# Loading the gate weights and the first piece of x without a cast, a square-root table loaded in tile 13, and a last tile in three pieces

## The chip, the cores and the metric

The kernel runs on the 8 cores of one Trainium2 chip. Each core computes one of the 8 batch elements with the same program; no core talks to another. The metric is the device time in microseconds (us) of the slowest core, the median over the runs shown.

## What is computed

One decoder layer: a single input projection of x (2048 tokens by 2048 columns per core), a forgetting-attention group of 8 heads, a Mamba-2 state-space group of 8 groups, an output projection of both and a LayerNorm of the residual. Cut to what the change touches:

```python
def hybrid_mixer(x, w_in, b_forget, ..., dt_bias, a_log, ..., w_out):
    proj = x @ w_in                                   # (b, l, D_PROJ)
    q, k, v, f_logit, z_att, z_ssd, xbc, dt_raw = jnp.split(proj, ...)
    log_f = log_sigmoid(f_logit + b_forget)           # forget gates, 8 columns
    att = fox_attention(q, k, v, log_f) * silu(z_att)
    dt = softplus(dt_raw + dt_bias)                   # 32 columns
    y = ssd_chunked(xs, dt, -exp(a_log), Bm, Cm) ...
    return concatenate([att, y]) @ w_out

x = layer_norm(alpha * x + h, ln_g, ln_b)             # (x-mu) * rsqrt(var+eps) * g + b
```

The 8 forget columns and the 32 dt columns of w_in are packed together as the gate weights, 64 columns wide, called fdt in the kernel.

## The kernel before, in words

**Data.** x comes transposed as xT, cut into 4 quarters q of 512 tokens and each quarter into 4 pieces j of 512 rows of the 2048 columns; a piece (q, j) is 1 MB of float32 in HBM and lies in SBUF as bf16, 128 partitions by 2048 elements, in the tile xq. The weights come as slabs of the same size (1 MB of float32, 2048 bf16 elements per partition): for each of 8 groups the slabs k, xs0, q, xs1, B, C and tok0 to tok3. The gate weights are half a slab (tile fdtw). All of these are loaded by GpSimd (POOL), whose DMA casts float32 to bf16 on the way (`slab_load`, line 620, and `x_load`, line 630). The list `stream` (line 634) gives the first 23 loads in order: fdt, (0,0), (0,1), k, (0,2), (0,3), xs0, q, xs1, the four pieces of quarter 1, B, C, and so on.

**Units.** The projection is cut into units of 16 matmuls of 512 columns (`unit_fm`, line 679, and `unit_tok`, line 694). A unit takes one slab and one quarter of x; it issues four matmuls for each of the four pieces of x, and each such four is an operation of its own that waits for its piece. There are 32 steps s (8 groups i by 4 quarters q) of some ten units each, and beside them run the attention of the step before (`attention`, line 873) and the state-space part (`ssd`, line 947). The gates of a quarter pass through `prologue_quarter` (line 705) and `prologue_tables` (line 730), which write the cumulated gates to HBM (tensors growd and arowd); from there SyncE (SP) reads them back, broadcast over the partitions, as gbc and rowb, 256 KB each. SP also writes the results att and yn to the HBM tensor mixd, and transposes xsf and BT through DMA.

**What sets the order.** The kernel is written as a list of operations with an engine, a modelled duration, a priority and the buffers they read and write. `schedule` (line 131) plays a model of the five engines and of the two DMA queues (those that POOL and SP issue) once on the host, taking on each engine the ready operation of the lowest priority number; the order that comes out is the order in which `emit` (line 209) writes each engine's instructions, with the semaphore waits that the buffers demand. So the order of all five engines is fixed by modelled times, and an edit of one load can move instructions anywhere behind it. Each engine works through its list in order: an instruction that waits holds up all behind it.

**The output part.** After step 31 come 16 tiles of 128 tokens (from line 1126): 96 matmuls each, in four banks of 512 columns; VectorE (DVE) adds the residual and takes statistics per bank. w_out is loaded into SBUF that x and the slabs give up, by POOL (tiles wo) and by SP (from a bf16 copy). For tiles 0 to 14 the inverse root is a power on POOL. For tile 15 it is a square root on ScalarE (ACT, line 1160) and a reciprocal on DVE, and the normalisation goes in four pieces of 512 columns, each by two SCALAR_TENSOR_TENSOR (gain lng, then offset lnb) and a store of its own. A square root of a constant stands at line 1125 with the priority of tile 12; it reads the constants alone, so the planner finds it ready at once.

## Time and profile before

| | |
|---|---|
| time, median of 3 runs | 1692.46 us (1691.54 to 1693.3) |
| the profiled execution's own time | 1690.16 us |
| its span on the slowest core (core 0) | 1688.6 us |
| spans of cores 0 to 7 | 1688.6, 1677.9, 1677.4, 1686.4, 1685.1, 1676.4, 1684.0, 1677.0 us |
| TensorE (PE) busy on core 0 | 1642.1 us, 97% |
| DVE, ACT, POOL busy | 1130.3, 852.0, 875.5 us |

The time is that of one execution from outside; the span reaches from the first to the last instruction of one core, here 1.6 us less. The profile is of one execution, and its own time lies 2.3 us under the median of the three runs. In the rows further down, PE is the matmul, PEld its weight load, POOL is GpSimd, SPq is SyncE's issue of DMAs. "L600" is line 600 of the kernel, a helper that records every plain DMA; "out<-in" names the tiles.

### The profile page before, as it was taken

The page shows a single profiled execution, that of the slowest core. Times are in us where ns is not written, and L with a number is a line of the kernel's source. Part 1 is how long each engine was busy: PE and PEld are TensorE (multiplying, and loading weights), DVE is VectorE, ACT ScalarE, POOL GpSimd, SP SyncE. Part 2 cuts the span into 40 slices and gives each one's busy share as a digit, 9 for nine tenths or more (in the row PEclk, how much of TensorE's full clock was granted, in tenths as well). Part 3 has the DMA queues.
Part 4 walks back from the last instruction along what each step waited for, and adds up shares of the span by engine and source line. Part 5 has one row for each costly group of instructions (what it writes and reads, how often), then busy time and mean ns, then how long its engine had stood idle before and what let it go on. Part 6 is the DMA issues. An engine that isn't in the chain of part 4 may idle for free.

```text
span 1688.6 us, 31896 instructions; the slowest of 8 cores (1676.4 to 1688.6 us)
## 1 busy us (share of the span) xinstructions
PE 1642.1 (97%) x9108; PEld 803.3 (48%) x9108; DVE 1130.3 (67%) x2341; ACT 852.0 (50%) x1977; POOL 875.5 (52%) x1379
## 2 busy tenths in 40 slices
PE   6999799999999999999999999999999999999997
PEld 2454354455455455455554454455444544444443
DVE  2577577676876877688767876876767766444444
ACT  2767566565666567666656666666666610000000
POOL 3266455564765677467646755665656523222221
PEclk9999899999999999999999999999999999999999
DMA  9965856785458345644662464239564676444431
GB/s 152 153 88 84 142 69 85 97 120 105 110 98 145 76 95 103 119 89 90 124 84 75 90 119 78 59 77 148 124 120 98 193 199 191 137 137 137 138 94 75
DMA packets 180538, 190.55 MB, mean 113 GB/s; under 512 B 118828, under 2 KB 137004, under 8 KB 175980
## 3 DMA queue, kind: packets, MB, share of 16 engines
q1 hardware_dynamic: 164060, 125.32, 32.9%
q0 software_dynamic: 16304, 63.18, 24.1%
q8 instruction: 76, 1.25, 0.3%
q14 instruction: 98, 0.80, 0.2%
HBM read 198.74 MB, written 39.85 MB: 141 GB/s over the span
## 4 chain that ended last, share of the span: by engine, by line
PE 91%; DMA 6%; DVE 1%; issue 1%; ACT 1%; POOL 0%; DVEq 0%; SPq 0%; ACTq 0%; POOLq 0%
PE bank L539 91%; DMA xq<-xT 2%; DMA mixd<-yn 1%; DMA rowb<-arowd 1%; DMA slab<-wpack 1%; DVE acc L572 0%; POOL xq L600 0%; DVE xt L572 0%; ACT L550 0%; PE bank L815 0%; POOL slab L600 0%; ACT ptmp L550 0%; ACT acc L550 0%; DVE BT L572 0%; POOL t L561 0%
## 5 line engine op out<-in xcount | busy, mean ns | idle before, releaser
L539 PE MATMUL bank<-xq,slab 128*128 128x512 bf16 x3072 | 729.6, 381 | 3.2 <-DMA slab<-wpack 2.3
L539 PE MATMUL bank<-slab,xq 128*128 128x512 bf16 x2048 | 483.5, 380 | 0.0
L539 PEld LDWEIGHTS bank<-xq,slab 128*128 128x128 bf16 x3072 | 294.8, 98 | 315.5 <-issue 12.7
L572 DVE SCALAR_TENSOR_TENSOR acc<-u,cst,acc 128x512 f32<-128x512 f32 x384 | 323.2, 844 | 85.2 <-ACT acc L550 58.0
L539 PEld LDWEIGHTS bank<-slab,xq 128*128 128x128 bf16 x2048 | 197.4, 98 | 208.8 <-issue 1.9
L550 ACT ACTIVATE dec<-rowb,nb 128x128 bf16<-128x128 f32 x512 | 202.8, 397 | 32.6 <-PE bank L539 21.7
L550 ACT ACT_TABLE_LOAD x16 | 20.5, 1283 | 317.4 <-DVE mv L1155 310.6
L550 ACT ACTIVATE P<-bank,boff 128x512 bf16<-128x512 f32 x192 | 131.2, 684 | 76.1 <-PE bank L539 74.5
L539 PE MATMUL bank<-wo,mTa 128*128 128x512 bf16 x704 | 163.7, 379 | 0.0
L572 DVE SCALAR_TENSOR_TENSOR xt<-xt,bank 128x512 f32<-128x512 f32 x64 | 43.9, 686 | 141.2 <-PE bank L539 140.9
L561 POOL TENSOR_TENSOR xdd<-xtok,dtde 128x256 bf16<-128x256 bf16 x120 | 85.6, 714 | 86.5 <-PE bank L539 65.5
L561 POOL TENSOR_TENSOR t<-t,xd 128x256 f32<-128x256 f32 x128 | 107.6, 841 | 42.9 <-DVE t L561 31.9
L539 PE MATMUL bank<-V,P 128*128 128x129 bf16 x1088 | 114.0, 221 | 8.6 <-DVE oa L561 8.6
L539 PE MATMUL bank<-slab,mTb 128*128 128x512 bf16 x512 | 121.7, 379 | 0.0
L550 ACT ACTIVATE u<-bank 128x512 f32<-128x512 f32 x128 | 76.2, 595 | 86.6 <-PE bank L539 86.0
L539 PEld LDWEIGHTS bank<-V,P 128*128 128x128 bf16 x1088 | 86.1, 98 | 67.6 <-issue 10.6
L539 PE MATMUL bank<-qT,kT 128*128 128x512 bf16 (+1 forms) x320 | 111.8, 349 | 3.8 <-ACT qT L550 3.8
L973 POOL TENSOR_SCALAR_AFFINE_SELECT rowb<-rowb 128x512 f32<-128x512 f32 x128 | 93.9, 735 | 36.7 <-DMA rowb<-arowd 36.4
L539 PEld LDWEIGHTS bank<-wo,mTa 128*128 128x128 bf16 x704 | 68.7, 98 | 81.6
L561 POOL TENSOR_TENSOR ss<-ss,cst 128x1 f32<-128x1 f32 x128 | 87.7, 685 | 33.4 <-DVE ss L567 29.2
L561 POOL TENSOR_TENSOR xd<-xtok,cst 128x256 f32<-128x256 bf16 x128 | 91.7, 716 | 25.6 <-ACT xd L550 22.5
L561 POOL TENSOR_TENSOR t<-t,gz 128x256 f32<-128x256 f32 x128 | 99.2, 775 | 10.0 <-DVE gz L572 2.3
(109 smaller groups left out, 2190.5 us busy)
## 6 DMA issues: line engine op xcount, KB each, us to landing
slab<-wpack POOLq DMA_DIRECT2D x80, 512.0 KB, 8.5
rowb<-arowd SPq DMA_DIRECT2D x128, 256.0 KB, 4.4
xt<-x_tok SPq DMA_DIRECT2D x16, 1024.0 KB, 5.0
out<-xt SPq DMA_DIRECT2D x15, 1024.0 KB, 3.9
xq<-xT POOLq DMA_DIRECT2D x16, 512.0 KB, 25.7
gbc<-growd SPq DMA_DIRECT2D x32, 256.0 KB, 4.8
mixd<-yn SPq DMA_DIRECT2D x128, 64.0 KB, 2.4
wo<-w_out POOLq DMA_DIRECT2D x11, 512.0 KB, 9.6
```

Source lines behind the costliest of these rows:

```text
L539: fns.append(lambda e, o=o, a=a, b=b, s=s, t=t: e.matmul(o, a, b, start=s, stop=t))
L550: return p.op("act", [lambda e: e.activation(out=o, in_=i, func=func, scale=scale, **kw)], dur, reads, writes, prio, tail=0.1)
L561: return p.op(eng, [lambda e: e.tensor_tensor(out=o, in0=a, in1=b, op=op)], dur, reads, writes, prio)
L572: return p.op("dve", [lambda e: e.scalar_tensor_tensor(out=o, in0=a, scalar=s, in1=b, op0=op0, op1=op1)], dve_us(n, nptr) + (0.12 if nptr ...
L973: p.op("pool", [lambda e, rb=rb: e.affine_select(v4(rb[:, :]), v4(rb[:, :]), [[0, 4], [1, 128]], ALU.is_ge, fill(e, -1e30), base=0, channe ...
```

## The change

Three edits. First, SP loads the gate weights and the piece (0,0) of x as float32 into two areas (sf over the gbc tiles, sx over the rowb and dec tiles, none of them in use so early), the piece in two halves, and ACT and DVE cast them in six parts of 512 columns. POOL's list loses its first two loads, so (0,1) is its first. The load of the constants cst, the first of SP's list before, now stands behind the three new loads; idn and rst wait for the cast of the fourth part instead of the piece. Second, the square root of a constant moves behind the statistics of tile 13, in the text and by a buffer that it reads. Third, the last tile's normalisation is cut into 1024, 704 and 320 columns instead of four times 512.

```diff
-    DMA("sp", [(cst[:, :], cpack[:, 0:200])], "cst", [], [b_cst], 0, 102400)
+    DMA("sp", [(cst[:, :], cpack[:, 0:200])], "cst", [], [b_cst], -2000, 102400)
...
-    stream = ["fdt", (0, 0), (0, 1), "k", (0, 2), (0, 3), "xs0", "q", "xs1", (1, 0), (1, 1), (1, 2), (1, 3), "B", "C",
+
+    sf = at(GBC_OFF, [128, 1024], F32, "sf")
+    sx = at(ROWB_OFF, [128, 2048], F32, "sx")
+    sfb = [b for _, b in GBC]
+    sxb = [b for _, b in ROWB + DEC]
+    DMA("sp", [(sf[:, :], wpack[:, 0:1024])], "sf", [], sfb, -3000, 1 << 19)
+    for h in range(2):
+        DMA("sp", [(sx[:, h * 1024:(h + 1) * 1024], xT[0, 0, :, h * 1024:(h + 1) * 1024])], "sx%d" % h, [],
+            [b_sx[h]] + (sxb if h == 0 else []), -2999 + h, 1 << 19)
+    for h in range(2):
+        e = ("act", "dve")[h]
+        CPY(e, fdtw[:, h * 512:(h + 1) * 512], sf[:, h * 512:(h + 1) * 512], 512, sfb, [b_fdt[h]], -500)
+    for n in range(4):
+        e = ("act", "dve")[n % 2]
+        CPY(e, xq[0][:, n, :], sx[:, n * 512:(n + 1) * 512], 512, [b_sx[n // 2]] + sxb, [b_x00[n]], -499 + n)
+    stream = [(0, 1), "k", (0, 2), (0, 3), "xs0", "q", "xs1", (1, 0), (1, 1), (1, 2), (1, 3), "B", "C",
               "tok0", "tok1", "tok2", "tok3", (2, 0), (2, 1), (2, 2), (2, 3)]
...
-    DMA("sp", [(idn[:, :], cpack[:, 200:456])], "idn", [b_xq[0][0]], [b_idn], 0, 131072)
+    DMA("sp", [(idn[:, :], cpack[:, 200:456])], "idn", [b_x00[3]], [b_idn], 0, 131072)
...
+    def xpiece(q, j):
+        return b_x00 if (q, j) == (0, 0) else [b_xq[q][j]]
...
-                [bs, b_xq[q][j]], [bkb[bk]], 1e6 + t + 0.2 * j)
+                bs + xpiece(q, j), [bkb[bk]], 1e6 + t + 0.2 * j)
...
-    ACT(mv[:, 0, 3:4], cc("prm", 4, 5), AF.Sqrt, 1, [b_cst], [b_mv[0]], base + 12 * TILE, bias=cc("prm", 4, 5), nptr=1)
...
-            for j in range(4):
-                js = slice(j * 512, (j + 1) * 512)
+            for j, (ca, cb_) in enumerate(((0, 1024), (1024, 1728), (1728, 2048))):
+                js = slice(ca, cb_)
...
+        if t == 13:
+            ACT(mv[:, 0, 3:4], cc("prm", 4, 5), AF.Sqrt, 1, [b_cst, b_st[1]], [b_mv[0]], tb + 22, bias=cc("prm", 4, 5), nptr=1)
```

**How instructions move.** Behind the first loads the planner's modelled times differ, and each engine's order differs in hundreds of places. Three places matter here.

PE, its first instructions, before (xq_43 is quarter 0 of x, slab_47 to slab_49 are the slabs k, xs0 and q):

```order
L539 MATMUL bank<-xq_43,fdtw_151 64x512 x8
L539 MATMUL bank<-xq_43,slab_47 128x512 x8
L539 MATMUL bank<-xq_43,fdtw_151 64x512 x4
L539 MATMUL bank<-xq_43,slab_47 128x512 x4
L539 MATMUL bank<-xq_43,fdtw_151 64x512 x4
```

and after the change:

```order
L544 MATMUL bank<-xq_43,fdtw_151 64x512 x12
L544 MATMUL bank<-xq_43,slab_47 128x512 x8
L544 MATMUL bank<-xq_43,fdtw_151 64x512 x4
L544 MATMUL bank<-xq_43,slab_47 128x512 x8
L544 MATMUL bank<-xq_43,slab_48 128x512 x16
```

The first 12 matmuls now take the gate weights with pieces (0,0), (0,1) and (0,2), where 8 did so before slab k came in; the sum of the work is the same.

SP in step 29, the stretch around the transpose of BT, before:

```order
L600 DMA rowb_99<-arowd 128x1x512
L600 DMA mixd<-yn_117 128x256
L598 DMA_TRANSPOSE btok_88<-BT_82 128x4x128
L600 DMA rowb_97<-arowd 128x1x512
L600 DMA mixd<-yn_118 128x256
L600 DMA gbc_121<-growd 128x1x512
```

and after:

```order
L605 DMA rowb_99<-arowd 128x1x512
L603 DMA_TRANSPOSE btok_88<-BT_82 128x4x128
L605 DMA mixd<-yn_117 128x256
L605 DMA rowb_97<-arowd 128x1x512
L605 DMA mixd<-yn_118 128x256
L605 DMA gbc_121<-growd 128x1x512
```

The transpose and the store of yn_117 have changed places; rowb_97 stands behind both in either version.

DVE in the same stretch, before (T_122 and T_123 are score tiles of the attention):

```order
L561 TENSOR_TENSOR T_122<-bank,gbc_121 128x512
L561 TENSOR_TENSOR t_66_108<-bank,ea_139 128x256
L572 SCALAR_TENSOR_TENSOR yn_117<-t_65_107,ss_115,normw_119 128x256
L561 TENSOR_TENSOR t_66_108<-bank,t_66_108 128x256
L572 SCALAR_TENSOR_TENSOR acc_62<-u_59,cst_63,acc_62 128x512
L561 TENSOR_TENSOR T_123<-bank,gbc_121 128x384
L572 SCALAR_TENSOR_TENSOR BT_82<-u_58,acc_61 128x512
```

and after:

```order
L566 TENSOR_TENSOR T_122<-bank,gbc_121 128x512
L577 SCALAR_TENSOR_TENSOR BT_82<-u_58,acc_61 128x512
L572 TENSOR_SCALAR ss_115<-ss_115 128x1
L566 TENSOR_TENSOR carry_110<-bank,carry_110 128x256
L566 TENSOR_TENSOR t_66_108<-bank,ea_139 128x256
L577 SCALAR_TENSOR_TENSOR acc_62<-u_59,cst_63,acc_62 128x512
L577 SCALAR_TENSOR_TENSOR yn_117<-t_65_107,ss_115,normw_119 128x256
```

BT_82, which the transpose reads, now stands directly behind T_122 instead of five instructions later.

## Rows read from the trace of the kernel before

**Rows 1.** The page: busy time by engine on core 0.
```profile
PE 1642.1 (97%) x9108; PEld 803.3 (48%) x9108; DVE 1130.3 (67%) x2341; ACT 852.0 (50%) x1977; POOL 875.5 (52%) x1379
```

**Rows 2.** Waits of PE on core 0: us in total, times, longest.
```profile
PE bank L539 <- DMA xq<-xT: 13.5, 5, 10.5
PE bank L539 <- DVE oa L561: 8.6, 1, 8.6
PE bank L539 <- ACT qT L550: 3.8, 1, 3.8
```

**Rows 3.** Chain that ended last, core 0, first 50 us: start, us, what.
```profile
8.00 41.10 DMA xq<-xT
```

**Rows 4.** Timeline of core 0, start: start, us, engine, operation, [idle before].
```profile
1.54 0.75 POOL L600 DMA_DIRECT2D fdtw<-wpack  x1 [0.84 <-POOLq L400]
...
10.51 1.89 PE L539 MATMUL bank<-xq,fdtw 128*64 128x512 bf16 x4 [10.51 <-DMA xq<-xT]
...
26.52 0.77 ACT L550 ACTIVATE ptmp<-bank,pr,cst 64x512 f32<-64x512 f32 x1 [19.64 <-PE bank L539]
...
35.85 0.69 DVE L579 COPY tokt<-bank 128x512 f32<-128x512 f32 x1 [1.22 <-PE bank L744]
```

**Rows 5.** Stretches of core 0: us, PE, PEld, DVE, ACT, POOL; PEclk, DMA share, GB/s.
```profile
2.00:3.00 1.00, 0.00 (x0) 0.00 (x0) 0.00 (x0) 0.00 (x0) 1.00 (x3) 1.00 0.45 105
...
4.00:5.00 1.00, 0.00 (x0) 0.00 (x0) 0.00 (x0) 1.00 (x1) 1.00 (x3) 1.00 0.70 113
...
10.00:20.00 10.00, 6.45 (x15) 2.12 (x16) 0.23 (x1) 0.00 (x0) 3.91 (x8) 1.00 1.01 168
...
1370.00:1450.00 80.00, 80.00 (x374) 36.30 (x372) 42.00 (x50) 0.00 (x0) 21.72 (x8) 1.00 0.63 194
```

**Rows 6.** Timeline of core 0, tiles 14 and 15: DVE and ACT.
```profile
1660.59 2.29 DVE L561 TENSOR_TENSOR xt<-xt,lng 128x2048 f32<-128x2048 f32 x1
...
1678.53 0.26 DVE L1155 BATCH_NORM_AGGREGATE mv<-st 128x2 f32<-128x24 f32 x1
1678.88 1.28 ACT L550 ACT_TABLE_LOAD   x1 [310.55 <-DVE mv L1155]
1680.17 0.29 ACT L550 ACTIVATE mv<-mv,cst 128x1 f32<-128x1 f32 x1
...
1680.84 1.42 DVE L572 SCALAR_TENSOR_TENSOR xt<-xt,mv,lng 128x512 f32<-128x512 f32 x2
...
1684.83 1.41 DVE L572 SCALAR_TENSOR_TENSOR xt<-xt,mv,lnb 128x512 f32<-128x512 f32 x2
```

**Rows 7.** Stretches of core 0, the last stores.
```profile
1684.50:1685.00 0.50, 0.00 (x0) 0.00 (x0) 0.50 (x2) 0.00 (x0) 0.00 (x0) 0.50 1.00 385
...
1687.50:1688.00 0.50, 0.00 (x0) 0.00 (x0) 0.00 (x0) 0.00 (x0) 0.00 (x0) 0.50 0.74 287
```

**Rows 8.** Timeline of core 0, step 29: DVE, then SP, then POOL.
```profile
1247.20 0.68 DVE L561 TENSOR_TENSOR T<-bank,gbc 128x512 f32<-128x512 f32 x1
...
1250.82 0.68 DVE L572 SCALAR_TENSOR_TENSOR BT<-u,acc 128x512 bf16<-128x512 f32 x1
...
1252.90 0.54 SPq L600 DMA_DIRECT2D rowb<-arowd  x1
...
1251.65 0.63 POOL L600 DMA_DIRECT2D wo<-w_out  x1 [1.40 <-PE bank L539]
...
1269.10 0.63 POOL L973 TENSOR_SCALAR_AFFINE_SELECT rowb<-rowb 128x512 f32<-128x512 f32 x1 [6.75 <-DMA rowb<-arowd]
```

**Rows 9.** The stretch behind it: one row of core 0, two of core 3.
```profile
1270.00:1280.00 10.00, 8.40 (x45) 4.01 (x46) 8.26 (x19) 6.58 (x16) 6.92 (x13) 0.83 0.15 33
...
1260.00:1270.00 10.00, 9.36 (x53) 4.38 (x50) 3.41 (x9) 3.46 (x9) 3.65 (x10) 1.00 1.07 217
1270.00:1280.00 10.00, 9.39 (x56) 4.66 (x57) 9.88 (x22) 7.32 (x18) 7.55 (x11) 1.00 0.23 57
```

**Rows 10.** Spans of the cores: the second slowest.
```profile
core 3: 1686.4 us, clock 0.994
```

More of the change, by code:

```diff
@@ L469, in build_program @@
     HAL = [(alloc([128, 4], F32, "hal"), Buf("hal%d" % i)) for i in range(4)]
+    ROWB_OFF = cur[0]
     ROWB = ring(3, [128, 512], F32, "rowb")
     DEC = ring(2, [128, 512], BF16, "dec")
+    assert cur[0] - ROWB_OFF == 8192
     CB = ring(2, [128, 128], BF16, "cb")
@@ L480, in build_program @@
     NW = ring(1, [128, 256], F32, "normw")
+    GBC_OFF = cur[0]
     GBC = ring(2, [128, 512], F32, "gbc")
@@ L507, in build_program @@
     fdtw = alloc([128, 1024], BF16, "fdtw")
-    b_fdt = Buf("fdt")
+    b_fdt = [Buf("fdt%d" % h) for h in range(2)]
+    b_sx = [Buf("sx%d" % h) for h in range(2)]
+    b_x00 = [Buf("x00_%d" % n) for n in range(4)]
     tokt = alloc([128, 4, 128], F32, "tokt")
@@ L518, in build_program @@
     late_bufs += b_tab
-    pro_bufs = b_pt + [b_tokt, b_tmp2, b_rst, b_fdt, b_idn]
+    pro_bufs = b_pt + b_fdt + [b_tokt, b_tmp2, b_rst, b_idn]
     assert cur[0] - poff >= 3 * 4096
@@ L620, in slab_load @@
     def slab_load(name, prio, gate=()):
-        if name == "fdt":
-            DMA("pool", [(fdtw[:, :], wpack[:, 0:1024])], "fdtw", [], [b_fdt], prio, 1 << 19)
-        else:
-            s = slot_of(*name)
-            o = woffs[name]
-            DMA("pool", [(slots[s][:, :], wpack[:, o:o + 2048])], "slot%d" % s, list(gate), [b_slot[s]], prio,
-                1 << 20, 300.0 if prio < -990 or name[1] > 1 else 230.0, after=pro_bufs if s >= NSLOT else ())
-            where[name] = s
+        s = slot_of(*name)
+        o = woffs[name]
+        DMA("pool", [(slots[s][:, :], wpack[:, o:o + 2048])], "slot%d" % s, list(gate), [b_slot[s]], prio,
+            1 << 20, 300.0 if prio < -990 or name[1] > 1 else 230.0, after=pro_bufs if s >= NSLOT else ())
+        where[name] = s
     def x_load(q, j, prio, gate=()):
@@ L642, in build_program @@
             slab_load((it, 0), n - 1000)
-    DMA("sp", [(idn[:, :], cpack[:, 200:456])], "idn", [b_xq[0][0]], [b_idn], 0, 131072)
-    DMA("sp", [(rst[:, :], cpack[0:64, coffs["rst"][0]:coffs["rst"][0] + 512])], "rst", [b_xq[0][0]], [b_rst], 0, 131072)
+    DMA("sp", [(idn[:, :], cpack[:, 200:456])], "idn", [b_x00[3]], [b_idn], 0, 131072)
+    DMA("sp", [(rst[:, :], cpack[0:64, coffs["rst"][0]:coffs["rst"][0] + 512])], "rst", [b_x00[3]], [b_rst], 0, 131072)
     CPY("dve", idb[:, :], idn[:, 0:128], 128, [b_idn], [b_idb], 0)
@@ L685, in unit_fm @@
         else:
-            W, sl, bs = 128, slots[where[name]], b_slot[where[name]]
+            W, sl, bs = 128, slots[where[name]], [b_slot[where[name]]]
         sv = sl[:, :].rearrange("p (k w) -> p k w", w=W)
@@ L701, in unit_tok @@
                   j == 3 and k == 3, 512, False) for k in range(4)],
-                [b_slot[s], b_xq[q][j]], [bkb[bk]], 1e6 + t + 0.2 * j)
+                [b_slot[s]] + xpiece(q, j), [bkb[bk]], 1e6 + t + 0.2 * j)
         return bk
@@ L1112, in load_mix @@
         ma, mb, bm = mtr[t % 3]
-        first = [pro_bufs + [b_xq[0][0]], conv_bufs, conv_bufs][t] if t < 3 else []
+        first = [pro_bufs + b_x00, conv_bufs, conv_bufs][t] if t < 3 else []
         ts = slice(t * 128, (t + 1) * 128)
@@ L1171, in build_program @@
         else:
-            bq = [Buf("rq%d" % j) for j in range(4)]
-            for j in range(4):
-                js = slice(j * 512, (j + 1) * 512)
+            bq = [Buf("rq%d" % j) for j in range(3)]
+            for j, (ca, cb_) in enumerate(((0, 1024), (1024, 1728), (1728, 2048))):
+                js = slice(ca, cb_)
                 rj = r[:, js]
-                STT(rj, rj, mv[:, k, 0:1], lng[:, js], ALU.subtract, ALU.mult, 512, [br, b_mv[k], b_ln], [bq[j]],
+                STT(rj, rj, mv[:, k, 0:1], lng[:, js], ALU.subtract, ALU.mult, cb_ - ca, [br, b_mv[k], b_ln], [bq[j]],
                     tb + 22 + 0.1 * j, 1)
-                STT(rj, rj, mv[:, k, 2:3], lnb[:, js], ALU.mult, ALU.add, 512, [b_mv[k], b_ln], [bq[j]],
+                STT(rj, rj, mv[:, k, 2:3], lnb[:, js], ALU.mult, ALU.add, cb_ - ca, [b_mv[k], b_ln], [bq[j]],
                     tb + 22 + 0.1 * j, 1)
```

4 lines of the change are left out of this document (1 added, 3 removed).

## The prediction, made before the changed kernel ran

> **What bounds the kernel now.** I first read the busy times: PE is busy for 1642.1 of 1688.6 us, 97% [rows 1]. The rest, some 46 us, is what an edit off PE can touch. The view of PE's waits says where most of it lies [rows 2]: 13.5 us in the first 50 us, waiting for pieces of x; one wait of 8.6 us for DVE's oa; and one of 3.8 us for ACT's qT. Behind PE's last matmul stands the last tile's normalisation and store. The chain of waits for the first 50 us is one entry: from 8.0 to 49.1 us it is DMA of x [rows 3]. So the start on core 0 is a stream of transfers, PE eats what arrives, and only at 49.2 us does PE's own work take over. An edit at the start is worth what it moves the end of that stream, not what it moves the first matmul. At the end everything is serial, so whatever goes there is gained in full.
>
> **The start.** The change takes half a megabyte (gate weights) and one megabyte ((0,0)) of source out of POOL's stream and puts them on SP's. The bytes read from HBM stay the same, those written to SBUF for these two double. Does the wider write cost more? In the stretch 10 to 20 us, all casting loads, 168 GB/s are written, so 336 GB/s read, at a share of 1.01 [rows 5]. In the stretch 1370 to 1450, float32 and bf16 moved as they are, 194 GB/s at a share of 0.63, which is 308 at full share [rows 5]. Per byte read the two are within a tenth of each other, so 1.5 MB costs about 4.5 us of the 16 engines either way (4.9 by the second rate), and the stream as a whole gets no shorter by the missing cast.
>
> What remains is that the stream begins sooner. POOL's first load is issued at 1.54 us and takes 0.75 us to issue [rows 4]; DMA's share is 0.45 in 2 to 3 us and 0.70 in 4 to 5 us, and at or above 1 on average from 10 us on [rows 5]. SP's transfers can fill those holes: 0.55 + 0.30 = 0.85 us. Bounds: nothing at all if the holes stay, at best the holes plus the 0.75 us of POOL's first issue, 1.6 us. I take **0.85 us**, since the holes are what the row shows.
>
> The Trainium skill ("DMA: Bandwidth & Descriptors", section "Issuing engines are not separate DMA queues") speaks against this edit: transfers started by different engines run on the same 16 DMA engines and interleave, so a second issuer saves only the sequencer's time. By that rule the start gives nothing, and the sum below would be 1.4 us instead of 2.25. The trace agrees as to the full share from 10 us on; the holes before it are what the rule leaves out.
>
> The first matmul, at 10.5 us [rows 4], may come sooner or later. The piece's two halves now share the engines with (0,1) and k of POOL's queue, and a cast stands behind them. A cast of 512 columns has no row from SBUF; the copy of 512 columns from a bank takes 0.69 us on DVE [rows 4]. Six casts, three on each engine, are 2.1 us each; but behind the landing of the last half only one counts, some 0.8 us with its hand-over. It is covered: before, PE waits again and again for data until 49 us, and ACT has nothing to do but short set-up until 26.5 us, having waited 19.6 us for PE [rows 4]. If PE starts at 13 instead of 10.5 us it has more pieces lying ready and takes 12 matmuls in a row. Were the cover gone, the cost would be up to those 2.5 us. Moving cst behind three loads on SP, and a wait of idn and rst for the cast of the fourth part, delays DVE's and ACT's set-up, whose first user comes at 26.5 us; at nothing. The areas sf and sx lie in tiles that are first filled after the first gates have been computed, later than that; at nothing.
>
> **The table load.** At the end ACT loads the square root's table: DVE's aggregate ends at 1678.79, the load runs from 1678.88 to 1680.16, the square root starts at 1680.17 [rows 6]. With the table loaded in tile 13 the square root starts right behind the aggregate, and the whole **1.28 us** go. ACT has been idle for 310 us there [rows 6], so the earlier load costs nothing, nothing else on ACT displaces the table, and the new buffer wait (tile 15's statistics behind a square root some tiles earlier) has more than a tile of room. The early load and square root at the start go too; ACT was idle there.
>
> The Trainium skill ("ScalarE: Activation LUTs", section "What ACT_TABLE_LOAD costs") gives 1283 ns for the load, and about 1380 ns of drain on top for a switch. The rows show the first and not the second: 1.29 us lie between the load's start and the square root's. By the page the sum would be 1.4 us larger.
>
> **Three pieces.** DVE's pairs of 512 columns come every (1684.83 - 1680.84) / 3 = 1.33 us, 0.665 us each; one instruction over 2048 columns takes 2.29 us [rows 6]. So a column costs (2.29 - 0.665) / 1536 = 1.06 ns and an instruction 0.12 us besides. Six instead of eight save 0.25 us on DVE. But the stores pay it back. 1 MB leaves at 385 GB/s [rows 7], 2.7 us in all. Before, the first half goes out while DVE works, and the last byte at about 1687.9 (0.74 of the stretch from 1687.5), 7.0 us behind the start of DVE's first piece; the second half's 1.4 us of bytes then began at 1686.5, 0.9 us after its first piece was ready at 1685.6 [rows 6, 7]. After, the order is 1024, 704 (gain), 1024, 704 (offset), 320, 320, and the first store can't be issued before 1.21 + 0.87 + 1.21 = 3.3 us; the same 0.9 us later bytes flow, and 2.7 us of them end at 6.9. Gain **0.1 us**; bounds -0.2 (larger store late) and +0.5 (0.25 on DVE and a quarter of a store's bytes fewer in the last one).
>
> **Sum.** 0.85 + 1.28 + 0.1 = 2.25 us less, with everything between as it was. The profiled execution took 1690.16 us by its own time (span 1688.6), so it would be 1687.9; the median of the runs is 2.3 us above that execution, and from it I get **1690.2 us**. A measurement of this kernel can tell a change from none at about 0.2%, 3.4 us, so this case counts as the same.
>
> **The middle.** Everything between 50 and 1650 us gets a new order on all engines. PE's work there is the same, so only waits can change, and those come from transfers. Here lie both larger rivals.
>
> **Rival B, a stall goes.** In step 29 SP issues rowb at 1252.90, behind the transpose of BT, and POOL's loads of w_out start at 1251.65; rowb takes so long behind four of those that POOL waits 6.75 us for it until 1269.10 [rows 8], and PE then waits 3.8 us for ACT's qT [rows 2] and then runs at a granted clock of 0.83 for 10 us [rows 9], another 1.7: 5.5 us. In the new order BT stands directly behind T_122, so at 1247.9 instead of 1250.82 [rows 8], and SP reaches rowb some 2.5 us sooner, ahead of the first large load. If that stall goes, core 0 falls to 1688.6 - 5.5 = 1683.1, but core 3, at 1686.4 [rows 10], lost only 1.25 us of PE there (0.64 + 0.61) [rows 9] and is then last with 1685.1. That gives 3.5 us more, 5.75 in all: **1686.7 us**, down to 1684 if other stalls ease too. For it: the order shown. Against it: gbc and the next rowb still stand behind the large loads, and all late cores must gain.
>
> **Rival C, a stall comes.** The same mechanism on the other side: a store of yn or a rowb load that the new order puts behind POOL's loads on a late core, at a place where DVE has no slack. Its price is between the two stalls of this trace, 5.5 and 8.6 us [rows 2], say 7: 1692.46 - 2.25 + 7 = **1697.2 us**. It decides from 2.25 + 3.4 = 5.6 us of new waiting on. The old order has two such places on core 0 [rows 2]; any new order draws again.
>
> **Rival D, the start gives nothing**, by the shared engines (the skill's rule above stands beside it): 1.4 us less, **1691.1 us**; with PE's first matmul late and uncovered, up to 1692.5.
>
> **Rival E, the change doesn't do what it says**: the table is loaded again in tile 15. Then 0.95 us less, **1691.5 us**.
>
> **Chances.** Forecast 0.38, B 0.33, C 0.17, D 0.10, E 0.02. Of the forecast's 0.38 some 0.05 fall beyond 3.4 us (a start at its upper bound). C is beyond 0.2% slower in 0.10 of its 0.17. Faster: 0.33 + 0.05, and 0.02 of C's small cases reversed by luck elsewhere, 0.40. Slower: 0.10. Same: 0.50. The range leaves out B's lowest and C's highest, about 0.1 each: 1684 to 1696.5.
>
> **What would show it.** Right: the chain's DMA entry ends near 48.2 us instead of 49.1; DMA's share near 1 from 2 us on; no table load between the last aggregate and the square root, and one in tile 13; the last byte 6.9 us behind DVE's first piece; PE's wait of some 8.6 us for DVE's oa still there. B shows as POOL not waiting for rowb in step 29 and cores 0, 3, 4, 6 nearer to the others. C shows as a new wait of PE of over 5 us on the slowest core. I am wrong if the slowest core's PE waits between 50 and 1650 us differ by more than 3 us from before in sum, or if the stream of x ends later than 49.1.

## The result, and the profile after

The changed kernel took 1680.58 us, median of 5 runs (1675.15 to 1972.43), beside 1693.3 us for the kernel before (5 runs, 1691.54 to 1697.65). The ratio to the kernel before is 0.9915, 95% interval 0.9894 to 0.9935: about 14 us less, where 2.25 us were forecast, and below the range. In some runs of this study cores ran at a much lower clock; those runs are in the medians, and in no ratio and no mean below.

The kernel's time is that of its slowest core, the worst of eight. A steadier number is the **mean core**: the mean span of the eight cores, over all runs in which no core's mean clock was under 0.985. The profiled execution after took 1675.15 us by its own time, with a span of 1673.6 us on core 1; its mean core is 1670.1 us, that of the profile before 1681.6.

The page of after, busy time and the granted clock in 40 slices, answers to [rows 1]:

```profile
PE 1635.6 (98%) x9108; PEld 801.4 (48%) x9108; DVE 1135.5 (68%) x2342; ACT 849.6 (51%) x1979; POOL 883.6 (53%) x1377
...
PEclk9999999999999999999999999999999999999999
```

PE's waits on core 1 of after (total, times, longest) answer to [rows 2]:

```profile
PE bank L544 <- ACT xq L582: 15.9, 1, 15.9
PE bank L544 <- DMA xq<-xT: 2.9, 1, 2.9
PE bank L544 <- ACT P L555: 1.6, 1, 1.6
```

The two entries for x make 18.8 us and slabs add 1.1, where 13.5 us of x and 2.3 us of slabs stood before. The 8.6 us for DVE's oa and the 3.8 us for ACT's qT have no successor, on this core or on any other: between 150 and 1650 us the longest single wait of any core is 2.4 us. Core 0 of before had a third wait of this size, at 331.9 us, which [rows 2] does not list; it is gone too. (oa is the attention's sum, which DVE adds up from a bank. cb and dec belong to the state-space part: cb is copied by DVE from a bank, dec is made from rowb and multiplied by cb.)

```profile
PE bank L539 <- DVE cb L579: 3.8, 1, 3.8
```

**Where the time went.** PE's idle time is the length of a stretch less PE's busy time. The clock's share is PE's busy time times one less the granted clock, taken in stretches of 1 us, since a low clock costs nothing while PE stands. Both are averaged over the eight cores.

| stretch, us | before: idle, clock | after: idle, clock | difference |
|---|---|---|---|
| 0 to 50 | 16.9, 0.0 | 18.4, 0.8 | +2.3 |
| 50 to 150 | 1.9, 0.0 | 2.1, 0.2 | +0.4 |
| **150 to 250** | **9.1, 2.2** | **2.2, 0.2** | **-8.9** |
| 250 to 1250 | 3.3, 0.4 | 2.7, 0.2 | -0.8 |
| 1250 to 1350 | 1.7, 0.5 | 0.8, 0.0 | -1.4 |
| last aggregate to the end | 9.86 | 8.64 | -1.2 |

The table's first line misleads. Idle time at the start is not all lost time, because PE's first matmuls took longer, whether it began early or late: four of them take 1.89 us at 10.5 us in before (core 0, [rows 4]), eight take 3.59 us at 15.9 us in after (core 1), and later four take 1.05 us, though the granted clock of all these stretches reads 1.00. A later one of before, core 0:

```profile
25.37 1.05 PE L539 MATMUL bank<-xq,fdtw 128*64 128x512 bf16 x4
```

What tells the start's worth is when PE reaches the same work. It begins the gate unit of quarter 1 (16 matmuls with fdtw) at 52.5 us before and at 52.4 us after, mean of eight cores. With -0.1 us in the place of the first line the sum is -12.0, and the mean cores differ by -11.5. Three quarters of that lie in one place. These are rows of before, core 0: first the timeline, DVE and PE.

```profile
199.37 0.48 DVE L572 SCALAR_TENSOR_TENSOR yn<-t,ss,normw 128x256 bf16<-128x256 f32 x1 [11.21 <-DMA mixd<-yn]
...
200.34 0.38 PE L539 MATMUL bank<-V,P 128*128 128x129 bf16 x2 [8.64 <-DVE oa L561]
```

Then its stretches (PE, PEld, DVE, ACT, POOL; granted clock, DMA share, GB/s):

```profile
190.00:195.00 5.00, 1.70 (x8) 0.58 (x6) 0.00 (x0) 1.31 (x4) 0.63 (x1) 1.00 1.01 175
195.00:200.00 5.00, 0.00 (x0) 0.00 (x0) 0.63 (x2) 0.00 (x0) 1.74 (x3) 0.60 0.94 166
200.00:205.00 5.00, 4.66 (x16) 2.15 (x17) 4.56 (x11) 1.73 (x4) 0.00 (x0) 0.50 0.99 157
205.00:210.00 5.00, 5.00 (x27) 2.38 (x26) 1.68 (x3) 3.68 (x8) 0.72 (x2) 0.88 1.11 187
```

DVE wants to write yn into a buffer whose last store was issued at 175.86; the slowest store of that stretch took 23.4 us to land, beside POOL's slab loads. DVE stands for 11.2 us, PE for 8.6, and when PE comes back it runs at a granted clock of 0.50, its lower level of 1.2 GHz, and then at 0.88. That costs core 0 half of 4.66 us and 0.12 of 5.00, 2.9 us in all. Here are the same stretches of after, core 1:

```profile
190.00:195.00 5.00, 5.00 (x31) 2.55 (x30) 3.65 (x8) 4.44 (x11) 2.28 (x6) 1.00 0.99 125
195.00:200.00 5.00, 5.00 (x30) 2.51 (x29) 5.00 (x12) 3.38 (x8) 2.17 (x4) 1.00 1.05 211
200.00:205.00 5.00, 5.00 (x30) 2.51 (x29) 2.71 (x6) 2.90 (x6) 0.00 (x0) 1.00 1.01 151
```

DMA is as full as before, PE has no hole, and the clock stays. The store of yn that was late before (issued near 176 us) lands after 12.9 to 17.6 us on the eight cores, where it took 14.2 to 25.0.

**The start**, timeline of core 1 of after, answers to [rows 4]:

```profile
1.52 0.89 SPq L605 DMA_DIRECT2D sx<-xT  x2
1.55 0.75 POOL L605 DMA_DIRECT2D xq<-xT  x1 [0.84 <-POOLq L400]
...
6.05 1.28 ACT L582 ACT_TABLE_LOAD   x1 [6.05 <-DMA sf<-wpack]
...
8.90 0.62 ACT L582 CAST xq<-sx 128x512 bf16<-128x512 f32 x1 [0.94 <-DMA sx<-xT]
...
15.03 0.62 ACT L582 CAST xq<-sx 128x512 bf16<-128x512 f32 x1 [5.51 <-DMA sx<-xT]
...
15.91 1.46 PE L544 MATMUL bank<-xq,fdtw 128*64 128x512 bf16 x3 [15.91 <-ACT xq L582]
```

and its stretches answer to [rows 5]:

```profile
2.00:3.00 1.00, 0.00 (x0) 0.00 (x0) 0.00 (x0) 0.00 (x0) 1.00 (x3) 1.00 0.65 111
4.00:5.00 1.00, 0.00 (x0) 0.00 (x0) 0.00 (x0) 0.00 (x0) 1.00 (x3) 1.00 0.99 258
```

The holes in DMA's share are largely filled (0.65 and 0.99 for 0.45 and 0.70). But the second half of the piece that PE needs first is there only at 15.0 us, and PE begins at 15.9 (14.2 to 16.3 on the eight cores) instead of 10.5 (10.4 to 12.4). The chain of waits of core 0 of after still has one DMA entry, which ends at 48.9 (49.1 in [rows 3]):

```profile
7.08 41.85 DMA xq<-xT
```

**The end**, timeline of core 1 of after, tile 13 and then tile 15, answers to [rows 6]:

```profile
1623.25 1.28 ACT L555 ACT_TABLE_LOAD   x1 [270.31 <-DVE st L1169]
...
1664.71 0.26 DVE L1172 BATCH_NORM_AGGREGATE mv<-st 128x2 f32<-128x24 f32 x1
1665.07 0.29 ACT L555 ACTIVATE mv<-mv,cst 128x1 f32<-128x1 f32 x1 [40.23 <-DVE mv L1172]
...
1665.74 2.15 DVE L577 SCALAR_TENSOR_TENSOR xt<-xt,mv,lng 128x1024 f32<-128x1024 f32 x2
```

and the last stretch with bytes to [rows 7]:

```profile
1672.00:1673.00 1.00, 0.00 (x0) 0.00 (x0) 0.00 (x0) 0.00 (x0) 0.00 (x0) 0.50 0.67 246
```

From the aggregate's end to the square root are 0.10 us now, 1.38 before: the load's 1.28 are gone in full. From the square root to the end are 8.53 us (1673.6 - 1665.07), 8.43 before (1688.6 - 1680.17). The last byte leaves at about 1672.67 (0.67 of that stretch), 6.93 us behind DVE's first piece, as forecast; the span ends 0.93 us after it, where it was 0.73.

### The profile page after: what moved, and what is told of

It is laid out like the page before. It is cut to its first block, busy times and chain, and to the rows that moved or that the text cites. A ratio compares the mean times of both kernels' runs of the same rounds, so it can differ in the third digit from the quotient of the medians.

```text
span 1673.6 us, 31910 instructions; the slowest of 8 cores (1664.3 to 1673.6 us)
## 1 busy us (share of the span) xinstructions
PE 1635.6 (98%) x9108; PEld 801.4 (48%) x9108; DVE 1135.5 (68%) x2342; ACT 849.6 (51%) x1979; POOL 883.6 (53%) x1377
## 4 chain that ended last, share of the span: by engine, by line
PE 92%; DMA 4%; issue 1%; DVE 1%; ACT 1%; SPq 0%; POOL 0%; another core or an unknown queue 0%; DVEq 0%; ACTq 0%; POOLq 0%
PE bank L544 91%; DMA mixd<-att 1%; DMA xq<-xT 1%; DMA rowb<-arowd 1%; DMA mixd<-yn 1%; DMA xtok<-xsf 0%; SPq L603 0%; DVE xt L577 0%; PE bank L833 0%; ACT L555 0%; SPq L605 0%; PE bank L762 0%; ACT u L555 0%; ACT dec L555 0%; DVE acc L577 0%
## 5 line engine op out<-in xcount | busy, mean ns | idle before, releaser
L577 DVE SCALAR_TENSOR_TENSOR acc<-u,cst,acc 128x512 f32<-128x512 f32 x384 | 328.1, 857 | 51.5 <-ACT acc L555 38.8
L555 ACT ACTIVATE dec<-rowb,nb 128x128 bf16<-128x128 f32 x512 | 202.2, 397 | 28.1 <-PE bank L544 16.2
L566 POOL TENSOR_TENSOR t<-t,xd 128x256 f32<-128x256 f32 x128 | 104.2, 814 | 39.3 <-DVE t L566 33.0
L991 POOL TENSOR_SCALAR_AFFINE_SELECT rowb<-rowb 128x512 f32<-128x512 f32 x128 | 101.5, 795 | 32.3 <-DMA rowb<-arowd 26.2
L566 POOL TENSOR_TENSOR t<-t,gz 128x256 f32<-128x256 f32 x128 | 103.5, 809 | 6.7
```

Source lines behind the costliest of these rows:

```text
L555: return p.op("act", [lambda e: e.activation(out=o, in_=i, func=func, scale=scale, **kw)], dur, reads, writes, prio, tail=0.1)
L566: return p.op(eng, [lambda e: e.tensor_tensor(out=o, in0=a, in1=b, op=op)], dur, reads, writes, prio)
L577: return p.op("dve", [lambda e: e.scalar_tensor_tensor(out=o, in0=a, scalar=s, in1=b, op0=op0, op1=op1)], dve_us(n, nptr) + (0.12 if nptr ...
L991: p.op("pool", [lambda e, rb=rb: e.affine_select(v4(rb[:, :]), v4(rb[:, :]), [[0, 4], [1, 128]], ALU.is_ge, fill(e, -1e30), base=0, channe ...
```

## Experiments

The mean core is given less that of the kernel before, which ran beside it on the same chip; the standard error of such a difference is 0.4 to 1.1 us. The runs e and r stood beside one such base, h1 to h4 beside a second, h5 to h8 beside a third, and i1 to i4 beside a fourth. In the table, "idle, clock" is for 150 to 250 us, mean of eight cores of the profiled execution, the clock counted as above.

| run | ratio to before, interval | mean core less before's, us | idle, clock |
|---|---|---|---|
| r_after | 0.9909 [0.9887, 0.9932] | -13.5 | 1.5, 0.0 |
| e1_tail | 1.0004 [0.9979, 1.0030] | -1.1 | 8.9, 2.1 (without cores 0 and 1, whose clock was low up to there) |
| e3_newstart_oldorder | 0.9985 [0.9973, 0.9997] | -1.7 | 8.8, 2.0 |
| e4_oldstart_neworder | 0.9926 [0.9905, 0.9946] | -12.1 | 2.4, 0.4 |
| h1_old | 0.9951 [0.9933, 0.9970] | -4.5 | 7.4, 2.6 |
| h2_new | 0.9907 [0.9883, 0.9931] | -12.9 | 1.7, 0.4 |
| h3_new_then_old | 0.9898 [0.9880, 0.9916] | -14.0 | 2.5, 0.4 |
| h4_old_then_new | 0.9980 [0.9964, 0.9997] | +1.0 | 7.6, 2.0 |
| h5_old_yn3 | 0.9976 [0.9964, 0.9987] | -1.6 | 9.6, 3.4 |
| h6_one_load | 0.9941 [0.9918, 0.9964] | -7.0 | 6.7, 1.8 |
| h7_draw_few | 0.9940 [0.9918, 0.9961] | -9.6 | 4.0, 0.8 |
| h8_draw_many | 0.9933 [0.9907, 0.9959] | -9.2 | 4.4, 1.6 |
| i4_old_again | 0.9940 [0.9920, 0.9959] | -5.6 | 8.3, 2.2 |
| i1_loads_late | 0.9955 [0.9937, 0.9972] | -7.8 | 7.0, 2.4 |
| i2_loads_late_yn3 | 0.9916 [0.9898, 0.9934] | -10.7 | 4.5, 1.0 |
| i3_new_load_early | 0.9897 [0.9875, 0.9919] | -14.5 | 1.5, 0.0 |

### Which part of the change: tail, start or order

The planner can be told modelled times for the first loads, so that the order of all five engines comes out as another kernel's, whatever the loads really are. In e1_tail the change's end is put into the kernel before (its second and third edit), and nothing else moves. In e3_newstart_oldorder the start is the changed kernel's and the order the old one; in e4_oldstart_neworder it is the reverse. All three have the new end. One thing of the start goes with the order: SP's load of cst is its first again in e3, so that the halves of the piece come later there (casts at 12.5 and 18.3 us on core 0) and PE begins at 18.1 to 19.9 us. The edit of e4:

```diff
         dma_free = {"pool": 0.0, "sp": 0.0}
+        free.update({"sp": 1.5})
+        dma_free.update({"sp": 9.738})
...
+            if o.at is not None:
+                o.fin = o.at
...
-            DMA("pool", [(fdtw[:, :], wpack[:, 0:1024])], "fdtw", [], [b_fdt], prio, 1 << 19)
+            DMA("pool", [(fdtw[:, :], wpack[:, 0:1024])], "fdtw", [], [b_fdt], prio, 0, issue=0.0).at = 8.76
```

**e1_tail.** 

> Theory O (the order of the middle, which the planner drew anew, carries the gain) and theory S (the new start itself does, by shifting the transfers in time) agree here: the old start and the old order with the new tail alone gain what the tail's rows give, 1.3 to 1.5 us, so 1690.5 to 1692.5 us against 1693.3, ratio 0.9992. The wait of PE for DVE's oa of some 8 us stays on most cores. If the tail alone gained 5 us or more, both would fall.

**e3_newstart_oldorder.** 

> New start and new tail, but the planner is given the old modelled times for the two loads, so that all five engines keep the old order behind the first instructions. Theory O: 1690 to 1695 us (tail 1.4 less, start 0 to 3 more), PE's wait of about 8 us for DVE's oa and the stall of step 29 on cores 0, 3, 4, 6 are still there. Theory S: 1679 to 1683 us as the changed kernel, and the wait for oa is gone.

**e4_oldstart_neworder.** 

> Old start (POOL loads with the cast) and new tail, but the planner is given the new modelled times, so that all engines have the changed kernel's order. Theory O: 1677 to 1681 us, as the changed kernel or up to 3 us faster where the new start costs something, and no wait of PE for oa. Theory S: 1690 to 1692 us with the wait for oa.

**r_after**, the changed kernel once more. 

> The changed kernel itself once more on this chip, as the fourth corner of start by order: both theories say 1679 to 1682 us.

Measured in mean cores: the end gives 1.1 us (from the last aggregate to the end of the span, 9.86 us became 8.60 on the mean core, 1.26). The new order gives 11.0 (e4 less e1, standard error 0.5). The new start gives 0.6 in the old order (e3 less e1, 0.4) and 1.4 in the new one (r_after less e4, 0.9). 1.1 + 11.0 + 1.4 = 13.5, which is r_after. PE begins in e3 some 8 us later than in e1, and the mean core is no longer for it: it reaches the gate unit of quarter 1 at 51.1 us, where cores 2 to 7 of e1 reach it at 51.9. The end alone is not visible in the ratio, 1.0004, because the slowest of eight cores varies by more. PE's longest wait between 150 and 250 us shows what separates the old order from the new. First e1_tail, core 0:

```profile
PE bank L539 <- DVE oa L561: 8.5, 1, 8.5
```

then e3_newstart_oldorder, core 0:

```profile
PE bank L549 <- DVE cb L589: 7.2, 1, 7.2
```

and e4_oldstart_neworder, core 0:

```profile
PE bank L544 <- POOL xdd L566: 1.1, 1, 1.1
```

Of the expectations, e4's came true in the time (1678.35 us, median) and in the wait. e3's came true in the waits, and in the time but for the start, which was to cost 0 to 3 us and gave 0.6. e1's gain of the end, 1.3 to 1.5 us, came as 1.1 on the mean core. r_after was put at 1679 to 1682 us, and the runs in its ratio took 1672.0 to 1679.8. So the gain is the order; the start that made the order change is worth about 1 us by itself, and no single pair here tells it from nothing.

### Which part of the order

The planner is run twice on the same operations, and the two orders are joined: up to a planned time of 300 us the one, behind it the other. From here on, transposes by DMA (for xtok, btok and mT) are replaced by plain DMAs of the same bytes; no such transpose lies between 160 and 204 us of before, where the stall is (the expectation of h1 says 150 to 250 us, but core 0 has some from 229 us on). The kernel then leaves the transposing out. h1_old is the base.

```diff
+    head = [i for i in a if ta[i] < CUT]
+    seen = set(head)
+    p.order = head + [i for i in b if i not in seen]
...
-                fns.append(lambda e, o=o, a=a: e.dma_start_transpose(out=o, in_=a))
+                fns.append(lambda e, o=o, a=a: e.dma_start(out=o, in_=a.rearrange("p (c d) -> p c d", d=128)))
```

**h1_old.** 

> Old start, new tail, old order on every engine. Left out here and in the next three runs: the transposes that DMA does for xtok, btok and mT, each replaced by a plain DMA of the same bytes with the same waits. No transpose lies in the stretch of the early stall (150 to 250 us), so PE should again wait 3.5 to 10 us for DVE oa or cb there on every core, and this run is the base of the next three. The plain transfers may shift the whole by some us, expected ratio to the kernel before 0.99 to 1.00.

**h2_new.** 

> As the run before, but with the changed kernel's order on every engine. The order theory: 10 to 13 us less than the old-order run with plain transfers, no PE wait of over 3 us between 150 and 250 us. If the gain came from where the transposes stand, it is under 4 us here.

**h3_new_then_old.** 

> Operations that the planner starts before 300 us in the changed kernel's order, all later ones in the old order, plain transfers. Theory 1 (the gain lies in the one stall between 150 and 250 us): that stall is gone, 7 to 10 us less than the all-old run. Rival (the gain is spread over the whole order, or lies in step 29): 0 to 4 us less.

**h4_old_then_new.** 

> The reverse: old order up to 300 us of planned time, the changed kernel's order behind it, plain transfers. Theory 1: the stall between 150 and 250 us stays on every core, 2 to 4 us less than the all-old run, from the wait for qT near step 29. Rival (spread or step 29): 8 to 12 us less.

The plain transfers alone give 3.4 us (h1 less e1), and with them the wait for qT near step 29 is gone on all cores even in the old order. PE waits 2.2 to 8.2 us for oa or cb in the stall of h1, on one core less than the 3.5 expected. The whole new order then gives 8.4 us (standard error 0.8), which misses the 10 to 13 expected and is far from the rival's 4. Its first 300 us alone give 9.5, in the upper part of what was expected: idle and clock between 150 and 250 us fall from 10.0 us (7.4 + 2.6) to 2.9, and the two profiled executions differ by 7.0 us (h1's is 2.3 us better than its mean). Theory 1 holds for the place, and the new order behind 300 us is worth nothing with plain transfers. h4_old_then_new missed both expectations: it is 5.5 us slower than h1. It keeps the stall, and from 250 to 350 us, at the joint of the two orders, it has 3.5 us of idle and 2.1 us of clock that h1 (0.2 and 0.0) has not. PE's waits of h4 on its slowest core 3, the whole run: three waits of which the largest is the stall and the other two lie at the joint.

```profile
PE bank L546 <- DVE cb L586: 11.1, 3, 8.5
```

### Which instruction holds the stall

h5_old_yn3 takes the reason for DVE's wait away, with a third buffer for yn, and leaves each engine's order alone. h6_one_load moves one load of POOL's (slot 10). h7 and h8 change one belief of the planner and take whatever order comes.

```diff
-            yn, byn = YN[k2]
+            yn, byn = yn3[len(y_ops) % 3], YN[k2][1]
...
+    p.order.remove(1014)
+    p.order.insert(p.order.index(1152) + 1, 1014)
...
-            "xq%d_%d" % (q, j), list(gate), [b_xq[q][j]], prio, 1 << 20, 300.0 if q < 2 else 230.0)
+            "xq%d_%d" % (q, j), list(gate), [b_xq[q][j]], prio, 1 << 20, 340.0 if q < 2 else 230.0)
```

**h5_old_yn3.** 

> All old order, plain transfers, but three yn buffers instead of two, so that DVE's yn no longer waits for the store of the one before last. Theory 2 (the stall moves on to the next transfer that is late, a load of rowb, as on the cores where the store came in time): no DVE wait for mixd<-yn, PE waits 5 to 9 us for DVE cb near 220 us instead, within 2 us of the all-old run with two buffers (1680.4). Rival (the late store alone): 5 to 8 us less, no PE wait of over 3 us between 150 and 250 us.

Measured: no DVE wait for a store, and PE waits 5.0 to 9.5 us for DVE's cb on every core. The mean core even gains less than with two buffers (-1.6 for -4.5 and -5.6), more than the 2 us of difference that were expected at most, and part of that is clock lost later, as said below. The stretch of the stall itself holds 13.0 us of idle and clock, where h1 and i4 have 10.0 and 10.5. Timeline of core 6, POOL, DVE and PE:

```profile
221.90 0.64 POOL L975 TENSOR_SCALAR_AFFINE_SELECT rowb<-rowb 128x512 f32<-128x512 f32 x1 [13.03 <-DMA rowb<-arowd]
223.38 1.21 DVE L574 SCALAR_TENSOR_TENSOR acc<-u,cst,acc 128x512 f32<-128x512 f32 x1 [11.45 <-POOL u L585]
...
226.69 0.37 PE L541 MATMUL bank<-xdd,btok 128*128 128x256 bf16 x1 [9.46 <-DVE cb L581]
```

Theory 2 holds: behind the late store stands a late rowb. POOL waits 13.0 us for it, DVE for POOL, PE for DVE. The old order has two gates in a row, and a core that gets through the first stands at the second.

The cores of single runs show the same without any edit. Here, for each core: the time from issue to landing of the store of yn that is issued near 176 us, then PE's waits for oa and for cb between 150 and 250 us.

| core | before | e3_newstart_oldorder | i1_loads_late (below) |
|---|---|---|---|
| 0 | 23.4: 8.6, 0 | 13.1: 0, 7.2 | 19.6: 4.8, 0 |
| 1 | 22.9: 8.2, 0 | 13.8: 0, 7.7 | 20.5: 5.7, 0 |
| 2 | 22.0: 7.3, 0 | 21.7: 7.0, 0 | 14.7: 0, 0 |
| 3 | 25.0: 10.2, 0 | 13.5: 0, 7.7 | 21.3: 6.5, 0 |
| 4 | 23.6: 8.9, 0 | 16.6: 1.9, 6.1 | 19.8: 5.0, 0 |
| 5 | 18.3: 4.1, 1.4 | 16.1: 1.4, 7.0 | 20.2: 5.4, 0 |
| 6 | 14.2: 0, 9.0 | 13.7: 0, 7.2 | 18.6: 4.0, 0 |
| 7 | 18.3: 3.5, 0 | 14.1: 0, 8.4 | 13.9: 0, 0 |

In the old order the wait for oa is what the store takes beyond some 14.7 us, and the long waits for cb are those of cores whose store came in time.

**h6_one_load.** 

> All old order, plain transfers, and one instruction moved: POOL's load of a slab that PE needs 40 us later (slot 10) stands behind the third select of rowb instead of ahead of the first, so 5 instead of 6 slab loads are ahead of them, as in the changed kernel's order. Theory 3 (this load takes the engines from the store of yn): the store lands in 17 us or less instead of 22 to 23, no PE wait of over 3 us for DVE oa between 150 and 250 us, 5 to 7 us less than the all-old run (1680.4), so 1673 to 1675. Rival (the stall moves on to the rowb loads behind): the wait for oa gives way to one for cb, within 2 us of 1680.4.

Measured: that store lands after 16.2 to 20.6 us instead of up to 23, and PE still waits 2.0 to 5.8 us for oa. Smaller, not gone; the mean core is 1.4 to 2.5 us better than in i4 and h1, which stood beside other bases. Theory 3 wanted 5 to 7 and no such wait, and had it too simple; its rival's wait for cb did not come either (1.4 us at most).

**h7_draw_few.** 

> All as in the all-old run with plain transfers, but the planner believes that the pieces of x of the first two quarters come at 340 instead of 300 bytes per ns; that redraws the order of all engines (some 2180 of PE's 9106 instructions stand elsewhere). Five slab loads are ahead of the third select of rowb. Theory 3: no stall of over 3 us between 150 and 250 us, 1672 to 1676 us. Rival (a redraw as such gives nothing, the changed kernel's order was a lucky one in other ways): 1680 give or take 3.

**h8_draw_many.** 

> Another redraw: the planner believes the slabs come at 280 instead of 300 bytes per ns. Now eight slab loads are ahead of the third select of rowb. Theory 3: the stall is there on every core and at least as long as in the all-old run (5 to 12 us), 1680 to 1686 us. Rival (the count of loads does not matter): 1672 to 1676 us, or no stall there.

Both redraws gain 3.7 to 5.1 us of mean core over the two runs of the old order, with five loads ahead of the selects in one and eight in the other. PE's longest wait from 150 to 250 us is 3.3 us in h7 and 4.3 in h8, and it is for other things:

```profile
PE bank L539 <- ACT P L550: 2.8, 1, 2.8
PE bank L539 <- POOL xdd L561: 1.5, 1, 1.5
```

```profile
PE bank L815 <- DVE BT L572: 4.3, 1, 4.3
```

(core 4 of h7, core 3 of h8). So the count of loads does not decide it, and Theory 3 falls for h8. The profiled executions of h5 to h8 lost 1.5 to 2.3 us of clock between 350 and 1250 us and 1.9 to 2.2 more up to 1350 (mean of eight cores; i4 lost 0.2 and nothing), and the kernel before has a mean core of 1684.6 us beside them, 1681 beside the others. So comparisons between these four and other runs are good to some 3 us only.

The next four ran without that loss (mean core of before 1681.4). Slots 10 to 12 are moved behind the next two selects of rowb in the old order (i1), the same with three yn buffers (i2), and slot 4 is put ahead of the first select in the new order (i3).

```diff
+    for i, j, after in ((1014, 1178, 1), (1016, 1329, 1), (1015, 1329, 1)):
+        p.order.remove(i)
+        p.order.insert(p.order.index(j) + after, i)
```

**i4_old_again.** 

> The all-old run with plain transfers again (kernel h1_old), as the base on this chip for the three beside it: PE waits 4 to 9 us for DVE oa or cb between 150 and 250 us on every core, ratio 0.995.

**i1_loads_late.** 

> All old order, plain transfers, two yn buffers; POOL's loads of slots 10, 11 and 12, which PE needs at 222 us and later, stand behind the next two selects of rowb. Theory 4 (these loads, ahead of small transfers, make the stall; the order of the other engines does not matter): PE waits under 3 us for DVE oa or cb on all cores, 7 to 11 us less than the all-old run. Rival (the store is late even so, since the order of DVE and SP matters): as in the run with one load moved, 2 to 6 us for oa stay, 1 to 4 us less than the all-old run.

**i2_loads_late_yn3.** 

> The same with three yn buffers. By both theories no wait for the store. Theory 4: no stall, as fast as the run with the new order, 7 to 11 us less than the all-old run. Rival (the rowb loads are late whatever POOL's loads do): 5 to 9 us for cb as with three buffers alone, no gain over the all-old run.

**i3_new_load_early.** 

> The changed kernel's order, plain transfers, and POOL's load of slot 4 put ahead of the first select of rowb, so six slab loads are ahead of them as in the old order. Theory 4: the stall comes back at least in part, PE waits 2 to 8 us for DVE oa or cb between 150 and 250 us, 3 to 10 us more than the changed kernel's order (ratio 0.993 to 0.997 instead of 0.991). Rival (the order of DVE and SP matters): no stall, 0.991.

i1: PE still waits 4.0 to 6.5 us for oa on six of eight cores, and no wait for cb is left. Moving the loads of slots 10 to 12 takes the wait for cb away and leaves the late store, which is issued ahead of them. The mean core gains 2.3 us over i4 (standard error 0.9), as the rival had said, and Theory 4 misses its 7 to 11. Cores 2 and 7, the two whose store came in time (table above), stand at neither gate, and their spans are 1665.6 and 1665.0 us, where the other six take 1672.7 to 1680.8 and the eight of i3, in the new order, 1663.1 to 1670.1. So on the two cores that found both gates open the old order is as fast as the new one.

i2: the store can't hold DVE any more, and with the order of DVE, ACT, PE and SP untouched it gains 5.2 us over i4. That lies between Theory 4's 7 to 11 and the rival's nothing. The ratio of 0.9916 looks like that of the changed kernel, but the plain transfers are in it; with them the new order has 0.9897 to 0.9907. What is left is a wait for dec, 1.0 to 4.9 us, and behind it a late rowb again: core 0 has the 4.9, and POOL waits there as shown last. Core 1 of i1, then core 1 of i2, then core 0 of i2:

```profile
PE bank L539 <- DVE oa L561: 5.7, 1, 5.7
PE bank L539 <- DVE dec L561: 5.4, 2, 4.3
```

```profile
PE bank L541 <- DVE dec L563: 3.1, 2, 2.2
```

```profile
224.25 0.64 POOL L975 TENSOR_SCALAR_AFFINE_SELECT rowb<-rowb 128x512 f32<-128x512 f32 x1 [8.36 <-DMA rowb<-arowd]
```

i3: no stall, -14.5, as good as any run here. The rival of Theory 4 holds for this one: in the new order one more load ahead does no harm.

**What is shown.** The gain is the new order of the first 300 us (h3, e4). Nearly all of it is the loss of one stall (stretches, all eight cores), which in the old order is made of two gates, a store of yn and a load of rowb. Opening the first alone gives nothing (h5), moving loads back so that the second opens 2.3 us (i1), both 5.2 (i2), against 9.0 for the new order beside the same base (i3 less i4). The 3.8 us between the last two are the rest that i2 keeps in the stall's stretch (5.5 us of idle and clock for 1.5). Two cores of i1 that met no late transfer had no such rest.

**What the new order does not do** is bring rowb sooner. POOL waits for it in the changed kernel too, 9.6 to 12.1 us at the longest on each of the eight cores, but PE then waits next to nothing. Core 1 of after:

```profile
208.12 0.63 POOL L991 TENSOR_SCALAR_AFFINE_SELECT rowb<-rowb 128x512 f32<-128x512 f32 x1 [10.94 <-DMA rowb<-arowd]
...
209.59 0.27 PE L544 MATMUL bank<-xdd,btok 128*128 128x256 bf16 x1 [0.57 <-POOL xdd L566]
```

The same goes for the store on core 3 of after: it takes 17.6 us, DVE waits 3.5 us for it, and PE has no wait of over 2.0 us. So the new order gains, as these rows show it, by what stands behind a late transfer and not by a sooner rowb: PE has other work until it lands. No run tests that by itself.

**What stays open** is which instructions do it. At the first gate two things changed together. On core 0, DVE is ready for the buffer 12.3 us after its store's issue before (199.37 - 11.21 - 175.86), and 14.0 us after it in the changed kernel, and finds it free. The store is also quicker: 12.6 to 14.7 us on 45 of the 48 cores looked at in the new order (after, r_after, e4, h2, h3, i3), 17.6 to 18.0 on the other three. No run took DVE's or SP's order alone, and none gave the new order three yn buffers.

## Why the prediction was wrong

- **Step that failed: "middle 0".** The sum took everything between 50 and 1650 us as it was, and the middle moved by 8.9 us in one stretch (11.3 us of idle and low clock before, 2.4 after); the new order as a whole measured 11.0 us (e4 less e1). On the slowest core PE's idle time between 50 and 1650 us went from 18.9 to 8.5 us, where the prediction had called itself wrong from 3 us of difference on. The text had said that the old order has two such places and that any new order draws again, and yet it kept both draws in the forecast. Worse, among "what would show it right" it listed the 8.6 us wait for oa as still there. This stall was not a property of the work; it belonged to the order that was being replaced.
- **Rival B had the right kind and the wrong place.** It priced only the stall of step 29. That one went just as written: SP issues rowb at 1239.07 on core 0, ahead of the first load of w_out at 1242.12, POOL waits for no rowb there, and no core waits for qT. It was worth 1.4 us on the mean core. The larger stall in [rows 2], on every core and dearer by its clock, was left out: the order was read at step 29 and not at 190 us. (On core 6 of before the wait there is for cb, 9.0 us, and not for oa.) Asked of that place alone, the rival would have been 1690.2 - 8.6 = 1681.6 us, and 1678.7 with core 0's 2.9 us of clock; 1680.58 was measured. That this is so near is in part luck: the slowest core is another one after the change, and core 0's third wait went too.
- **The clock was priced in one place and not in the other.** B adds 1.7 us of low clock to a wait of 3.8 (1.4 of them while PE is busy). The stall at 190 us cost 2.2 us of clock on the mean core besides 9.1 of idle time, and rival C's prices, 5.5 and 8.6 us, have it in the first and not in the second.
- **Table load: right.** 1.28 forecast, 1.28 measured, and no drain besides: 0.10 us lie between aggregate and square root now. The 1.38 us of drain that the Trainium skill adds ("ScalarE: Activation LUTs", section "What ACT_TABLE_LOAD costs") did not show.
- **Three pieces: right up to the last byte, wrong by 0.2 in all.** The last byte came 6.93 us behind DVE's first piece, 6.9 forecast; the span's end follows it 0.2 us later than before, which the sum had taken as unchanged, so 0.1 us is lost and not gained.
- **Start: inside its bounds, and not measured well enough to say more.** 0.85 forecast, bounds 0 and 1.6; 0.6 and 1.4 measured by pairs of equal order, with standard errors of 0.4 and 0.9. The holes were filled, as [rows 5] let one expect. The stream's end is 48.9 us on core 0, not 48.2, so this sign of being right came at a quarter of its size. The first matmul came at 15.9 instead of the 13 I had written, and the cover held, even in e3 with a first matmul at 18 to 20 us. That PE idles 1.4 us more in 0 to 50 us is the order's as much as the start's: e4, with the old start and the new order, has 18.2 us idle there, 1.3 more than before.
- **The rule on shared engines** (the Trainium skill, "DMA: Bandwidth & Descriptors", section "Issuing engines are not separate DMA queues") was right as to the bandwidth: between 4 and 7 us the share is 0.96 to 0.99 with two issuers, and the stream of x ends 0.2 us sooner on core 0. The first piece landed late while POOL's loads were on their way; that fits the rule, and no run takes these loads away to show it.
- **The chances.** Cases of "a stall goes" had 0.33. Of the five other orders tried (the changed kernel's, the two redraws, the two joined ones), only the one that keeps the old head has a wait for oa or cb of over 3 us between 150 and 250 us. The old order was the bad draw of the six, which speaks for a higher chance than 0.33.

## What to carry to other kernels

Where a planner fixes the order, an edit of one load is two edits, and here the second was some ten times the first: pin the order by the planner's modelled times, and measure each alone. List every stall of the old profile, on every core, and for each ask whether the new order keeps the conditions for it; here it went in four of five other orders. Its price is the wait plus the low clock behind it, counted while PE works. Before a small transfer that someone waits for, look at the whole row of gates: opening the first may only show the next. And a transfer may stay as late as it was, if PE has other work until it lands. Judge a start by when PE reaches the same work, not by its first matmul and not by its idle time.

## What was not expected of the hardware

- A store of 64 KB took 14 to 25 us from issue to landing beside slab loads of another queue (before, eight cores), and a load of rowb (256 KB) kept POOL waiting for 13.0 us (h5). In the middle of such a wait, between 180 and 185 us on core 0 of before, DMA's share was 0.46; why the store did not land there stays open.
- Two halves of one piece, issued one behind the other from 1.52 us on, were there 6 us apart (casts at 8.90 and 15.03).
- PE's first matmuls of 512 columns take 0.45 to 0.47 us each and those from 25.4 us on 0.22 to 0.26 (before, core 0), while the granted clock of all these stretches reads 1.00. A first matmul 4 to 8 us later cost nothing in after and e3 (gate unit of quarter 1 at 52.4 and 51.1 us, 52.5 before).
- After a wait of 8.6 us PE's granted clock was at its lower level, 0.50, in the next 5 us; counted while PE works, the low clock makes up 2.2 of the stall's 11.3 us on the mean core.
- h5 to h8 lost some 2 us of clock each between 1250 and 1350 us with 0.2 to 0.4 us of PE's idle time there; what took it stays open.
- Plain transfers in the place of the transposing ones are worth 3.4 us of mean core in the same order (h1 less e1).
